# Two-layer decoder step: gate stage with its side work behind the last gate tile, row-wise waits in the mixing tiles, another order in the last output chunks

## The chip, the cores and the metric

The kernel runs on all 8 cores of one Trainium2 chip. Every core computes 128 rows of the prompt and one of the eight samples, and most of the work on the prefix that its rows need (the cores share no results). The time is that of the slowest core, in device microseconds (us); three runs of the kernel before gave 1067.51 to 1077.72 us, median 1069.82 us.

## The reference

Two layers, each `x = x + Mixer(RMSNorm(x))`, and a final RMSNorm, for a prompt of 1024 rows and 8 samples of 4 new rows, at width 1024, all in float32.

```python
# layer 0: causal pooling with windows 2, 4, 8, 16, one per group of 512 channels
u, z = split(rmsnorm(x) @ w_in_pool)                        # 2048 each
pooled = windowed_mean(u) - u                               # by group
y = concat(pooled[g] @ mix[g] for g in range(4)) * scale * silu(z)
x = x + y @ w_out_pool
# layer 1: forgetting attention, 16 heads of 64
q, k, v, z, f = split(rmsnorm(x) @ w_in_attn)               # 1024 each, f 16
logf = log_sigmoid(f + b_f); c = cumsum(logf)
p = softmax(q.k / 8 + c[t] - c[s], causal)                  # samples: over 4096 cached rows too, by a page table
x = x + ((p @ v) * silu(z)) @ w_out_attn
y = rmsnorm(x) * final_norm
```

Outputs are y, the last 15 rows of u, and the new rows of k, v and logf.

## The kernel before

Channels lie on the partitions, the 1032 token columns (1024 of the prompt, 4 of the sample, 4 of padding) along the free axis, in three blocks of 344. Every float32 operand of a product is cut into a high part, rounded to the matmul's float32r, and a low part, the rest: `h_hi`/`h_lo`, `y_hi`/`y_lo`, `po_hi`/`po_lo`, `w_hi`/`w_lo`. A product is three matmuls: high by high, high by low, low by high.

**Weights** come in chunks of 512 KB in the order of the list `CH`. For each, SP issues the load into a slot as soon as the slot's last tile is done, ACT casts it to `w_hi` (L654), and POOL, or DVE for the few chunks in `VECTOR_LOWS`, subtracts it to `w_lo` (L564, L1369). PE waits for the low part of a chunk (`wait_low`) before its tile.

**Five programs**, one for each engine, are written out by hand. An engine works strictly in the order of its program and waits on semaphores; the wait stands in its queue, and everything behind it waits too.

**Layer 0** goes over four groups g of 512 channels. For each there are four u tiles (72 matmuls), pooled on DVE by `pool_tile`, which ends with `po_hi` and `po_lo` of one row of four (L1319, L1323) and counts `dve_po`; four z tiles; four m tiles (36 matmuls, over the four pooled rows); and four o chunks, each with four tiles of 18 matmuls that are added into x (`add_out`, L1349). A tile takes one of two PSUM halves in turn (`tile_start` waits until that half is emptied, `tile_free`). `mix_tile` empties an m tile (L1336) and splits the result into `y_hi` (L1342) and `y_lo` (L1343); `dve_y` counts the low parts. The chunk ("o", 3, 2) comes right behind the last m tile: its first two tiles are done together, row by row. During the last two o chunks ACT and DVE already form `h_hi` and `h_lo` of layer 1 (`norm_tile`, L661, and `norm_low`, L1241), each x row as soon as it has its last add, and POOL sums the squares (L571).

**Layer 1** begins with the first value chunks (`first_values`), the norm factor and the forget values. Then come 8 query tiles and 8 gate tiles, q and g, for the core's own 132 columns only: 16 matmuls each (L849), in six PSUM banks in turn. DVE empties each by three instructions (L1536, L1537, L1538 for gates), and counts `own_free`. ACT, in order, casts a chunk and then applies the gate function to the gate tile four chunks back (L711), for which it waits for the eviction. Between gate tiles, DVE also makes the low parts of gate chunks 0, 3 and 6 (`low`), the forget operations (`forget_rows`, five instructions on 128x144, L1455 to L1459, behind gate tile 0) and the query copies (`sample_queries`, 16 small copies into `q_bd`, L1497, and two into `q_n`, behind gate tile 4). `mask_rows` comes behind all. The next tile on PE is value tile (1,0), 72 matmuls; its bank half is that of gate tiles 4 to 6, so it waits until gate tile 6 is emptied. Behind it on PE stand the forget transposes (`forget_back`, which waits for `forget_rows`), value tile (1,1), and from then on value tiles in turn with scores of the samples (`unit_scores`, L958) against cached keys that POOL gathers (`key_rows`). SP stores the forget values behind the load of value chunk (1,0); POOL waits for that store before it clears `ckq` and begins to gather. Then come k tiles, the attention and the output product.

Of the kernel before, what the change touches and what calls it, by code (L numbers as in the profile page):

```python
# [25 lines left out]
P = 128  # L26
NCORES = 8
DM, SEQ, NQ, PW = 1024, 1024, 4, 2048
KT = DM // P
TT = SEQ // P  # L30
T = 1032
# [194 lines left out]
def build(nc, x_t, state_t, weights, small_w, b_forget, consts, pad, cache_k, cache_v, cache_logf, pages, pages_gu,  # L226
# [3 lines left out]
    with ExitStack() as ctx:  # L230
# [10 lines left out]
        def sem(name):  # L241
            return ctx.enter_context(nc.semaphore(name))
# [150 lines left out]
        def thirds(row):  # L393
# [21 lines left out]

        dve_cst, dve_po, act_z, dve_y, dve_c, dve_pool = (
            sem(n) for n in ("dve_cst", "dve_po", "act_z", "dve_y", "dve_c", "dve_pool"))

# [68 lines left out]
        def sync_program(sp):  # L487
# [27 lines left out]
            for n in range(2, len(CH)):  # L515
# [6 lines left out]
                if CH[n] == ("g", 0, 7):  # L522
# [7 lines left out]
                    sp.dma_start(sel[:, :], consts[0:NH, C_SEL:C_TM]).then_inc(ld_sel, 16)  # L530
                if CH[n] == ("v", 1, 0):
                    sp.wait_ge(dve_lf, 3)
                    sp.dma_start(logf_out, lf[0][:, :, :]).then_inc(st_lf, 16)
# [264 lines left out]
        def tensor_program(pe):  # L798
# [203 lines left out]
            for n, c in enumerate(CH):  # L1002
# [30 lines left out]
                elif kind == "m":  # L1033
                    pe.wait_ge(dve_po, 4 * g + 4)
                    row_tile(c, n, po_hi, po_lo, 4)
                elif c == ("o", NG - 1, 2):

                    halves = [tile_start(c + (j,)) for j in range(2)]
                    for k in range(2):
                        pe.wait_ge(dve_y, 4 * g + 3 + k)  # L1040
                        for j, half in enumerate(halves):
                            mm = row_step(half, n, y_hi, y_lo, 2, k, P * j, 512)
                            if k == 1:
                                mm.then_inc(tile_done[half], 1)
# [177 lines left out]
        def vector_program(dve):  # L1222
# [109 lines left out]
            def mix_tile(g, d):  # L1332
# [6 lines left out]
                if (g, d) == (0, 0):  # L1339

                    dve.wait_ge(st_dec, 32)
                link(V.tensor_copy(y_hi[:, d % 2, :], t1[:, 0:T]))  # L1342
                V.tensor_tensor(y_lo[:, d % 2, :], t1[:, 0:T], y_hi[:, d % 2, :].bitcast(F32), ALU.subtract).then_inc(dve_y, 1)  # L1343
# [39 lines left out]
            for n in range(N_MIX):  # L1383
# [24 lines left out]
                elif i < 2 or g == NG - 1:  # L1408
                    for j in range(4):
                        add_out(c, j)  # L1410
                        if c == ("o", NG - 1, 2) and j >= 2:
                            norm_low(1, j - 2)
                        if c == ("o", NG - 1, 3) and j < 2:
                            norm_low(1, 2 + j)
            for k in range(4, KT):
                norm_low(1, k)
# [115 lines left out]
            for f in range(KT):  # L1532
# [6 lines left out]
                low(CH_AT[key] + 3)  # L1539
                if f == 0:  # L1540
                    forget_rows()
                if f == 4:
                    sample_queries()
            mask_rows()

            def sample_decay_rows():
# [308 lines left out]
```

## Time and profile before

| | us |
|---|---|
| median of 3 runs | 1069.82 |
| the profiled execution | 1069.16 |
| its span on the slowest core (core 4) | 1067.3 |
| spans of the eight cores | 1058.1 to 1067.3 |
| PE busy | 1011.0 (95%) |
| DVE busy | 571.4 (54%) |
| POOL busy | 334.9 (31%) |
| ACT busy | 204.1 (19%) |

The times in the trace count from the start of the span. An engine's row in a timeline gives start, duration, engine, line, operation and tiles; what stands in brackets is the idle time before it and what ended it. A row of busy time by stretch gives the stretch and its length, then for PE, PE's weight loads, DVE, ACT and POOL the busy time and the number of instructions, then the granted share of the TensorE clock on the mean, the busy share of the DMA engines, and GB/s.

### The profile page before, as it was taken

To read this page: it belongs to the slowest core of one execution; us is meant where nothing else is said; L and a number is where in the kernel's file an instruction comes from. 1 tells how busy PE (TensorE), PEld (TensorE's weight loads), DVE (VectorE), ACT (ScalarE), POOL (GpSimd) and SP (SyncE) were. 2 spreads that over 40 slices of the span, in tenths; PEclk is the share of its full clock that TensorE was granted. 3 is DMA by queue.
4 is the path that set the end of the run, shared out by engine and by line. 5 is a ranking of instruction groups with operands and counts; after the bars stand their busy time and mean duration, and the time that the engine had idled before them with its cause. 6 is when DMAs were issued, how large, how long until landed. Compare 5 with 4: busy or idle time off the path is not lost.

```text
span 1067.3 us, 16218 instructions; the slowest of 8 cores (1058.1 to 1067.3 us)
## 1 busy us (share of the span) xinstructions
PE 1011.0 (95%) x7258; PEld 955.1 (89%) x7258; DVE 571.4 (54%) x794; ACT 204.1 (19%) x258; POOL 334.9 (31%) x185
## 2 busy tenths in 40 slices
PE   4989999999999999999999999997799999999987
PEld 4889999999999999999999999897799898884556
DVE  5797333573333694334695335859476530015675
ACT  5400201000201000201000203445000011003542
POOL 5621313211313211313111313748345614423221
PEclk9899999999999999999999999999899999999999
DMA  8112111111112111112111111156278634558110
GB/s 255 35 30 51 50 50 60 40 36 45 50 50 60 40 41 41 49 50 60 40 40 40 50 51 52 50 177 202 59 235 246 216 113 126 177 179 225 65 39 22
DMA packets 29023, 93.29 MB, mean 87 GB/s; under 512 B 3413, under 2 KB 5749, under 8 KB 28794
## 3 DMA queue, kind: packets, MB, share of 16 engines
q1 hardware_dynamic: 19194, 58.22, 18.0%
q0 software_dynamic: 9328, 33.84, 10.5%
q8 instruction: 57, 0.93, 0.4%
q10 hardware_dynamic: 432, 0.19, 0.1%
q14 instruction: 12, 0.10, 0.0%
HBM read 90.04 MB, written 2.20 MB: 86 GB/s over the span
## 4 chain that ended last, share of the span: by engine, by line
PE 79%; DVE 12%; DMA 1%; issue 1%; ACT 1%; POOL 1%; DVEq 0%
PE ps L820 61%; PE ps L894 2%; PE ps L895 2%; PE ps L896 2%; PE ps L1074 2%; PE ps L849 2%; PE ps L981 2%; PE ps L958 1%; DVE pp_nm L1639 1%; DMA k_raw<-in_cache_k,k_idx 1%; DVE x L1349 1%; PE ps L1117 1%; PE ps L1082 1%; DVE hl L1241 1%; DVE po_lo L1323 1%
## 5 line engine op out<-in xcount | busy, mean ns | idle before, releaser
L564 POOL TENSOR_TENSOR w_lo<-w_raw,w_hi 128x1024 fp32r<-128x1024 f32 (+2 forms) x98 | 225.8, 2314 | 584.5 <-ACT w_hi L654 584.5
L820 PE MATMUL ps<-hl,w_hi 128*128 128x344 f32 (+1 forms) x1920 | 361.3, 324 | 21.4 <-DVE hl L1241 15.8
L820 PEld LDWEIGHTS ps<-hl,w_hi 128*128 128x128 f32 x1920 | 313.6, 190 | 33.3 <-issue 30.9
L820 PE MATMUL ps<-hl,w_lo 128*128 128x344 f32 (+1 forms) x960 | 204.9, 322 | 0.3 <-issue 0.3
L654 ACT CAST w_hi<-w_raw 128x1024 fp32r<-128x1024 f32 (+2 forms) x105 | 101.5, 974 | 457.5 <-DMA w_raw<-in_weights 457.4
L820 PEld LDWEIGHTS ps<-hl,w_lo 128*128 128x128 f32 x960 | 162.3, 190 | 0.6 <-issue 0.6
L1349 DVE TENSOR_TENSOR x<-x,ps 128x1032 f32<-128x1032 f32 x64 | 78.5, 1229 | 65.8 <-PE ps L820 65.3
L820 PE MATMUL ps<-y_hi,w_hi 128*128 128x344 f32 (+1 forms) x384 | 81.7, 321 | 3.7 <-DVE x L1349 2.2
L820 PE MATMUL ps<-y_lo,w_hi 128*128 128x344 f32 (+1 forms) x384 | 81.1, 320 | 0.0
L820 PE MATMUL ps<-y_hi,w_lo 128*128 128x344 f32 (+1 forms) x384 | 81.0, 319 | 0.0
L894 PE MATMUL ps<-w_hi,hl 128*128 128x256 f32 (+1 forms) x240 | 69.6, 290 | 7.8 <-DVE z_t L1538 7.4
L1330 DVE TENSOR_TENSOR t<-ps,r_bc 128x1032 f32<-128x1032 f32 x16 | 19.7, 1232 | 94.9 <-PE ps L820 94.9
L820 PEld LDWEIGHTS ps<-y_hi,w_hi 128*128 128x128 f32 x384 | 63.6, 188 | 5.9 <-DVE x L1349 4.1
L895 PE MATMUL ps<-w_lo,hl 128*128 128x256 f32 (+1 forms) x240 | 68.7, 286 | 0.0
L896 PE MATMUL ps<-w_hi,hl 128*128 128x256 f32 (+1 forms) x240 | 68.4, 285 | 0.0
L820 PEld LDWEIGHTS ps<-y_hi,w_lo 128*128 128x128 f32 x384 | 64.1, 188 | 0.0
L820 PEld LDWEIGHTS ps<-y_lo,w_hi 128*128 128x128 f32 x384 | 63.9, 188 | 0.0
L695 ACT ACTIVATE t<-t 128x1032 f32<-128x1032 f32 x16 | 17.1, 1068 | 239.1 <-DVE t L1330 239.1
L1336 DVE SCALAR_TENSOR_TENSOR t<-ps,par,t 128x1032 f32<-128x1032 f32 x16 | 20.7, 1293 | 66.9 <-PE ps L820 66.9
L1604 DVE TENSOR_TENSOR k_all<-ps,r_bc 128x1032 f32<-128x1032 f32 x8 | 9.8, 1228 | 85.4 <-PE ps L820 85.4
L894 PEld LDWEIGHTS ps<-w_hi,hl 128*128 128x128 f32 x240 | 46.4, 193 | 9.3 <-issue 8.8
L1241 DVE SCALAR_TENSOR_TENSOR hl<-x,par,hl 128x1032 fp32r<-128x1032 f32 x16 | 46.0, 2918 | 5.7 <-ACT hl L661 5.7
(228 smaller groups left out, 1352.4 us busy)
## 6 DMA issues: line engine op xcount, KB each, us to landing
w_raw<-in_weights SPq DMA_DIRECT2D x86, 512.0 KB, 5.5
x<-in_x_t SPq DMA_DIRECT2D x8, 516.0 KB, 16.0
w_raw<-in_weights SPq DMA_DIRECT2D x16, 256.0 KB
s_sb<-decay SPq DMA_DIRECT2D x1, 1024.0 KB, 7.3
w_raw<-in_weights SPq DMA_DIRECT2D x2, 408.0 KB
out_k<-k_all SPq DMA_DIRECT2D x1, 528.0 KB, 20.9
out_y<-out_g SPq DMA_DIRECT2D x2, 264.0 KB, 2.1
k_raw<-in_cache_k,k_idx POOLq DMA_INDIRECT x32, 6.1
```

The lines of the kernel that those rows point to most:

```text
L564: nc.gpsimd.tensor_tensor(w_lo[s][:, 0:width], w_raw[s][:, 0:width], w_hi[s][:, 0:width].bitcast(F32), ALU.subtract).then_inc(pool_wl, 1)
L654: nc.scalar.copy(w_hi[s][:, 0:width], w_raw[s][:, 0:width]).then_inc(act_wh, 1)
L820: mm = nc.tensor.matmul(out, w, a[b], start=first and i == 0, stop=last and i == 2)
L849: mm = nc.tensor.matmul(ps[:, own_bank(key), 0:2 * OWN].rearrange("p (h t) -> p h t", h=2), w[:, c], both(k), start=k == 0 and w is w_hi[s ...
L894: nc.tensor.matmul(out, high, w_hi[s][:, c], start=k == 0, stop=False)
L895: nc.tensor.matmul(out, high, w_lo[s][:, c], start=False, stop=False)
L896: mm = nc.tensor.matmul(out, low, w_hi[s][:, c], start=False, stop=k == KT - 1)
L981: mm = nc.tensor.matmul(b7[32 * j:32 * j + 16, 0:256], turned_rows(p // 8)[:, p % 4, c:c + 4, :].rearrange("p c q -> p (c q)"), v_pg[PAGE_ ...
L1074: nc.tensor.matmul(ps[:, score_bank(r) + b, :], q_t[rows, f, 0:P], k_all[rows, f, 512 * b:512 * b + 512], start=True, stop=False, tile_pos ...
L1241: V.scalar_tensor_tensor(h_lo[:, k, :], x[:, k, :], par[:, W_G + KT * n + k:W_G + KT * n + k + 1], h_hi[:, k, :].bitcast(F32), ALU.mult, A ...
L1336: freed(V.scalar_tensor_tensor(thirds(t1[:, 0:T]), half_ps(TILE[key][0]), par[:, col:col + 1], thirds(t2[:, 0:T]), ALU.mult, ALU.mult), key)
L1349: freed(V.tensor_tensor(row, row, half_ps(TILE[key][0]), ALU.add), key)
```

## The change

Four edits. (1) `forget_rows` and `sample_queries` leave the loop over the gate tiles and stand behind it, with `mask_rows` between them; SP's store of the forget values goes behind the load of value chunk (1,1). (2) The m tiles wait for their pooled rows one by one instead of for all four at the start. (3) The first two tiles of ("o", 3, 2) do the high parts of their second row for both tiles, then the low parts for both; a new semaphore `dve_yh` counts the high parts. (4) One norm low part, of x row 3, moves from between the last adds to behind them.

```diff
+                if CH[n] == ("v", 1, 1):      # was ("v", 1, 0)
                     sp.wait_ge(dve_lf, 3)
                     sp.dma_start(logf_out, lf[0][:, :, :]).then_inc(st_lf, 16)
...
                 elif kind == "m":
-                    pe.wait_ge(dve_po, 4 * g + 4)
-                    row_tile(c, n, po_hi, po_lo, 4)
+                    row_tile(c, n, po_hi, po_lo, 4, lambda k: pe.wait_ge(dve_po, 4 * g + k + 1))
                 elif c == ("o", NG - 1, 2):
                     halves = [tile_start(c + (j,)) for j in range(2)]
-                    for k in range(2):
-                        pe.wait_ge(dve_y, 4 * g + 3 + k)
+                    pe.wait_ge(dve_y, 4 * g + 3)
+                    for j, half in enumerate(halves):
+                        row_step(half, n, y_hi, y_lo, 2, 0, P * j, 512)
+                    w, s = (w_hi, w_lo), SLOT[n]
+                    pe.wait_ge(dve_yh, 4 * g + 4)
+                    for low in range(2):
+                        if low:
+                            pe.wait_ge(dve_y, 4 * g + 4)
                         for j, half in enumerate(halves):
-                            mm = row_step(half, n, y_hi, y_lo, 2, k, P * j, 512)
-                            if k == 1:
+                            at = slice(512 + P * j, 512 + P * j + P)
+                            for part in w[:2 - low]:
+                                for b, (first, width) in enumerate(BLOCKS):
+                                    mm = nc.tensor.matmul(half_ps(half)[:, b, 0:width], part[s][:, at],
+                                                          (y_lo if low else y_hi)[:, 1, first:first + width],
+                                                          start=False, stop=low == 1)
+                            if low:
                                 mm.then_inc(tile_done[half], 1)
...
-                link(V.tensor_copy(y_hi[:, d % 2, :], t1[:, 0:T]))
+                V.tensor_copy(y_hi[:, d % 2, :], t1[:, 0:T]).then_inc(dve_yh, 1)
+                dve.wait_ge(dve_yh, 4 * g + d + 1)
...
-                        if c == ("o", NG - 1, 3) and j < 2:
-                            norm_low(1, 2 + j)
-            for k in range(4, KT):
+                        if c == ("o", NG - 1, 3) and j == 0:
+                            norm_low(1, 2)
+            for k in range(3, KT):
                 norm_low(1, k)
...
                 low(CH_AT[key] + 3)
-                if f == 0:
-                    forget_rows()
-                if f == 4:
-                    sample_queries()
+            forget_rows()
             mask_rows()
+            sample_queries()
```

## Rows read from the trace of the kernel before

**Rows 1.** The page, busy time by engine; then busy time from 764 to 964 us.

```profile
PE 1011.0 (95%) x7258; PEld 955.1 (89%) x7258; DVE 571.4 (54%) x794; ACT 204.1 (19%) x258; POOL 334.9 (31%) x185
...
764.00:964.00 200.00, 197.12 (x1872) 177.91 (x1870) 75.70 (x114) 16.41 (x19) 85.73 (x72) 1.00 0.58 180
```

**Rows 2.** Waits of PE, whole span: us in total, times, longest.

```profile
PE ps L894 <- DVE z_t L1538: 7.4, 1, 7.4
...
PE ps L820 <- issue: 2.9, 3, 1.6
PE ps L849 <- DVE w_lo L1369: 2.6, 2, 1.3
...
PE ps L820 <- DVE t L1336: 1.6, 1, 1.6
```

**Rows 3.** Busy time and granted clock (PEclk) by stretch, core 4, columns as above.

```profile
64.00:70.00 6.00, 4.71 (x22) 4.74 (x23) 5.90 (x7) 2.33 (x2) 2.63 (x1) 0.72 0.11 43
...
752.00:758.00 6.00, 5.52 (x27) 5.55 (x28) 1.27 (x6) 2.16 (x4) 0.00 (x0) 0.53 0.00 0
754.00:756.00 2.00, 2.00 (x11) 2.00 (x11) 0.00 (x0) 0.16 (x1) 0.00 (x0) 0.50 0.00 0
758.00:760.00 2.00, 2.00 (x19) 2.00 (x18) 0.00 (x0) 0.00 (x0) 0.00 (x0) 1.00 0.04 8
```

**Rows 4.** Timeline of DVE, gate stage.

```profile
732.97 2.48 DVE L1455 TENSOR_TENSOR lf<-lf,lf 128x144 f32<-128x144 f32 x1
...
741.11 1.85 DVE L1538 TENSOR_TENSOR z_t<-z_t,r_bc 128x132 f32<-128x132 f32 x1
742.89 7.26 DVE L1497 COPY q_bd<-q_t 32x32 f32<-32x32 f32 x16
...
752.08 0.30 DVE L1538 TENSOR_TENSOR z_t<-z_t,r_bc 128x132 f32<-128x132 f32 x1
```

**Rows 5.** Timeline of PE: gate tile 6 and value tile (1,0).

```profile
740.60 0.39 PE L849 MATMUL ps<-hl,w_hi 128*128 128x264 f32 x1 [1.34 <-DVE w_lo L1369]
...
752.48 0.55 PE L894 MATMUL ps<-w_hi,hl 128*128 128x256 f32 x1 [7.39 <-DVE z_t L1538]
```

**Rows 6.** Timeline of POOL, 716 to 775 us.

```profile
717.96 17.33 POOL L564 TENSOR_TENSOR w_lo<-w_raw,w_hi 128x1024 fp32r<-128x1024 f32 x6 [2.31 <-ACT w_hi L654]
740.20 7.32 POOL L564 TENSOR_TENSOR w_lo<-w_raw,w_hi 128x1024 fp32r<-128x1024 f32 x3 [4.91 <-ACT w_hi L654]
...
772.25 4.75 POOL L564 TENSOR_TENSOR w_lo<-w_raw,w_hi 128x1024 fp32r<-128x1024 f32 x2
```

**Rows 7.** Timeline of ACT: gate function of tile 1.

```profile
737.72 0.32 ACT L711 ACTIVATE z_t<-z_t 128x132 f32<-128x132 f32 x1 [6.65 <-DVE z_t L1538]
```

**Rows 8.** Busy time and granted clock, core 3, columns as in rows 1.

```profile
724.00:730.00 6.00, 4.20 (x22) 4.11 (x22) 5.66 (x10) 4.27 (x4) 5.81 (x3) 0.73 0.54 187
```

**Rows 9.** Timeline at m(3,0): PE, then DVE.

```profile
570.04 0.71 PE L820 MATMUL ps<-po_hi,w_hi 128*128 128x344 f32 x3 [1.57 <-issue]
...
568.63 1.30 DVE L1323 TENSOR_TENSOR po_lo<-t,po_hi 128x1024 fp32r<-128x1024 f32 x2
```

**Rows 10.** Timeline of DVE in the last two output chunks.

```profile
655.62 1.23 DVE L1349 TENSOR_TENSOR x<-x,ps 128x1032 f32<-128x1032 f32 x1 [2.28 <-PE ps L820]
...
661.19 3.43 DVE L1241 SCALAR_TENSOR_TENSOR hl<-x,par,hl 128x1032 fp32r<-128x1032 f32 x1
...
675.81 1.23 DVE L1349 TENSOR_TENSOR x<-x,ps 128x1032 f32<-128x1032 f32 x1 [0.29 <-PE ps L820]
676.95 12.19 DVE L1241 SCALAR_TENSOR_TENSOR hl<-x,par,hl 128x1032 fp32r<-128x1032 f32 x4
```

**Rows 11.** Timeline of SP's queue: the forget store.

```profile
736.85 0.34 SPq L533 DMA_DIRECT2D out_logf<-lf  x1
```

**Rows 12.** The page, DMA issues: size, median us to landing.

```profile
w_raw<-in_weights SPq DMA_DIRECT2D x86, 512.0 KB, 5.5
...
out_k<-k_all SPq DMA_DIRECT2D x1, 528.0 KB, 20.9
```

More of the change, by code:

```diff
@@ L414, in build @@
             sem(n) for n in ("act_h", "act_sq", "pool_sq", "dve_h", "dve_v", "act_r", "dve_r"))
-        dve_cst, dve_po, act_z, dve_y, dve_c, dve_pool = (
-            sem(n) for n in ("dve_cst", "dve_po", "act_z", "dve_y", "dve_c", "dve_pool"))
+        dve_cst, dve_po, act_z, dve_yh, dve_y, dve_c, dve_pool = (
+            sem(n) for n in ("dve_cst", "dve_po", "act_z", "dve_yh", "dve_y", "dve_c", "dve_pool"))
         dve_tot, pe_tri, dve_dec, dve_ix = (sem(n) for n in ("dve_tot", "pe_tri", "dve_dec", "dve_ix"))
@@ L530, in sync_program @@
                     sp.dma_start(sel[:, :], consts[0:NH, C_SEL:C_TM]).then_inc(ld_sel, 16)
-                if CH[n] == ("v", 1, 0):
+                if CH[n] == ("v", 1, 1):
                     sp.wait_ge(dve_lf, 3)
```

## The prediction

> **What bounds the kernel.** I read the page first: PE is busy for 95% of the span [rows 1], and the chain that ended last is mostly PE. Only what lets PE start earlier, or keeps its clock up, shortens the run. The waits of PE [rows 2] say where that can be: one of 7.4 us at L894 (the first value tile of group 1, held by an eviction of a gate tile), two of 2.6 us together at L849 for low parts of weights on DVE, 1.6 us at L820 ahead of the first tile of ("o",3,2), and a part of L820's "issue" waits. The granted clock [rows 3] shows what the long one costs besides: from 752 to 758 it is at 0.53 on the mean, so at half level (1.2 of 2.4 GHz) until about 757.6, while PE already works.
>
> **The gate stage, before.** In time order on DVE [rows 4]: low part of gate tile 3 until 733.0, the five instructions of the forget operations from 732.97 to 736.8, evictions of gate tiles 1 to 3 at 0.87 us each, low part of tile 6 from 739.33 to 740.55, eviction of tile 4 until 742.96, the query copies 742.89 to 750.52, and only then the evictions of tiles 5, 6, 7. PE waits 1.34 us for tile 6's low part and starts the value tile at 752.48, right behind the eviction of gate tile 6 (752.08 + 0.30) [rows 5, 4]. Its last gate matmul was issued at 744.9.
>
> Some DVE rows are long for their work: L1538 takes 0.30 us at 752.08, but 1.85 us at 741.11; L1455 takes 2.48 us where its like take 0.31. Each long one ends where an instruction of POOL's low parts ends: POOL runs six back to back until 735.29 and three from 740.20 to 747.52 [rows 4, 6]. So an operation that reads two SBUF operands is held until POOL's current one (2.4 us) is through, and gets in before the next. The Trainium skill, "SBUF — State Buffer", section "SBUF: two separate sides", has this as an exclusive lock on a shared port pair, taken by whoever starts first; by this rule no eviction slips past a running low part, which speaks against part of the gain, and the trace agrees. With it the start of the value tile moves by 6.4 us below, without it by 9.4.
>
> **The gate stage, after**, on the clock of before. Eviction of tile 1: two PSUM reads from 733.05, then the multiply held until 735.3, done 735.5. Tile 2 at 736.35, tile 3 at 737.2 (0.87 us each). ACT, in order: gate function of tile 1 at 735.5 instead of 737.72, cast for tile 6 until 736.8, for tile 7 until 738.1 (1.05 us a cast, [rows 7]). Low part of tile 6: 737.2 to 738.4, so PE, which ends tile 5 at 739.1, does not wait. POOL's low part of tile 7: 738.4 to 740.8; PE does tiles 6 and 7 until 743.1 (1.96 us a tile). POOL goes on with the low parts of the two value chunks, 740.9 to 743.3 and 743.4 to 745.7. The multiplies of tiles 4, 5, 6 are each held by one of these three and end at 740.9, 743.5, 746.0. PE starts the value tile at 746.1 instead of 752.5: **-6.4 us**, 1.3 of it the wait for the low part. Were the evictions not held, PE would start at 743.1: -9.4.
>
> The moved work then stands behind gate tile 7 (evicted at 746.9) and beside the value tile. POOL has no low part left, so: forget operations 5 x 0.31, mask cast 0.22, copies 7.26 + 0.36 less the 2 x 2.2 us for which two of them were held, in all 5.1 us, until 752. The cover is the value tile, 72 matmuls, which ends at 755 to 757. At the held prices of before the same work is 3.9 + 0.2 + 7.6 = 11.7 us, until 758.6, 1.5 to 3.5 us past the cover; that is the upper bound. The forget transposes come behind that tile on PE and need only the first five.
>
> **The clock.** On this core PE works 5.1 us of the value tile at half level (752.5 to 757.6); a stretch at that level passes 11 matmuls in 2 us, at the full level 19 [rows 3], so it loses 5.1 x (1 - 11/19) = 2.1 us. After the change 3.0 us idle remain (743.1 to 746.1). Near ones: around the wait before 65.29 (3.6 us idle) the clock was 0.72 on the mean of 6 us, which is 3.4 us at half level; on core 3, with 1.8 us idle in 724 to 730, it was 0.73, 3.2 us [rows 3, 8]. So I expect it again, for 3.4 us, all of them beside work: 3.4 x (1 - 11/19) = 1.4 us, with 0 and 2.1 as bounds. Change: **-0.7 us**, bounds -2.1 and 0.
>
> **Waits row by row in the mixing tiles.** m(3,0) waits 1.57 us, until the low part of row 3 ends (568.63 + 1.30); rows 0 to 2 were ready at 559.1 [rows 9]. Their 27 matmuls take 4.2 us, from 568.5 to 572.7, and cover row 3: **-1.6 us**. m(0,0) stands behind the wait for `tot`, no other m tile waits [rows 2]. The 48 added waits: the o tiles already wait so, without a gap; 0.
>
> **First tiles of ("o",3,2).** The new order lets high parts go before y_lo is ready. But the 1.6 us wait there is for the bank that L1336 empties, until 650.83; y_hi is ready at 652.07, y_lo at 653.34, and PE comes to row 1 only at 651.09 + 18 x 0.157 = 653.9 [rows 10]. Nothing is saved. It costs something: half 0 was complete after 27 of 36 matmuls, now after 33. The first add starts 6 x 0.157 = 0.94 us later, tile 2, which starts right behind it at 656.90, too, and from its add (1.23 us, until 661.2) on DVE is busy without a pause until 672.6, with PE waiting for each add: **+0.9 us**.
>
> **One low part fewer between the last adds.** norm_low(1,3) stood behind the add that released PE at 672.7; the add after it releases no tile that PE waits for. PE's next start hangs on the last add, at 675.81, which waits for PE [rows 10]. So 0 there. Behind it DVE has five low parts instead of four: 12.19 us [rows 10] become at most 15.3, until 692.3. The high values cover until 689.4, the norm sums and the low ones until 697.4, and low part 7 is wanted at 694; with POOL's sums ended at 688 the last are faster. 0, at most +1.
>
> **Queues.** SP passed v(1,1) behind the forget store, now the store behind v(1,1): that chunk goes out at 735.2 instead of 737.24, but v(2,0), v(2,1) at 749 instead of 742.9 and 745.1 [rows 11]. They are cast on ACT ahead of the gate functions of tiles 6 and 7, wanted much later, and POOL's low part of v(2,0) comes behind the first four key gathers (772.25, about 7 us earlier after) [rows 6]. Margin 10 us. POOL waits for the store before its memset at 764.62; the store goes out at 748.5. Covered. The added semaphore replaces another: 0.
>
> **Sum.** -6.4 - 0.7 - 1.6 + 0.9 + 0 = -7.8 us. Behind it PE is busy for 197 of 200 us [rows 1] and nothing there runs by a time of its own, so the gain arrives whole. The profiled execution took 1069.16 us (span 1067.3 and 1.9 around it), 0.7 below the median of the runs: 1069.16 - 7.8 = **1061.4 us**.
>
> **Rivals.**
> A. The evictions are not held: POOL's low parts come later than I put them, or DVE gets in. PE starts at 743.1 with no idle time and no half level: -9.4 - 2.1 - 1.6 + 0.9 = -12.2, 1057.0 us. For: three evictions at 737 ran in 0.87 us. Against: POOL's queue is full just then. 0.17.
> B. The backlog moves: the moved work costs the held 11.7 us and delays the eviction of value tile (1,0) by up to 3.5 us, for which PE waits before (1,1) as it does 0.38 us now. -4.3, 1064.9 us. Against: POOL is idle. 0.13.
> C. Slower. v(2,0), issued at 749, lands late among the eight cores' loads; POOL stands at its low part with the key gathers of unit 1 behind it, and PE waits in the unit scores. It decides from a landing of 10 + 4.8 us, and beats the gain from 23 us; loads here land in 5.5 us, the slowest transfer on the page took 20.9 [rows 12]. At 26 us it gives +3, 1072 us. 0.03.
> D. The change does not do what it says: something other than forget operations and copies keeps gate tile 6 from its eviction. Then only -1.6 + 0.9, 1068.5 us. Against: they are the rows between. 0.04.
> The forecast has 0.63, with a range of its own from 1059 to 1064 (clock bounds, and one POOL instruction more or less at the norm low part of 661.19, 3.43 against 2.30 us).
>
> **Numbers.** The range takes in A and B: 1056.5 to 1066.5. A measurement of this kernel can tell about 1% from no change, that is 1059.1 and 1080.5. Faster: A and a part of the forecast's lower end, 0.22. Slower by over 1%: the far end of C, 0.02. Within: 0.76.
>
> **What would show it.** L894's wait near 3 us instead of 7.4 and the value tile started 6 us earlier; no wait of L849 before gate tile 6; L1538 long three times; q_bd copies in about 3 us; the "issue" wait before m(3,0) gone; tile ("o",3,2,2) about 1 us behind its bank. It is wrong if the wait at L894 persists, if one appears at L944, L958 or the value tile (1,1), or if PE's half level lasts over 7 us.

## The result, and the profile after

The changed kernel took **1062.88 us** on the median of seven runs (1060.16 to 1064.96), the kernel before 1071.09 us in seven runs beside it (1067.51 to 1085.74). The ratio is **0.992, with a 95% interval from 0.9891 to 0.9948**: 5.6 to 11.7 us faster, between the medians 8.2. The forecast was 1061.4 us, or 7.8 us less than the profiled execution of before. The profiled execution of the changed kernel took 1062.97 us, 6.2 less than that of before (1069.16).

The page of the changed kernel, busy time by engine (to be read beside [rows 1]):

```profile
PE 1011.2 (95%) x7258; PEld 955.1 (90%) x7258; DVE 569.6 (54%) x794; ACT 204.0 (19%) x258; POOL 329.5 (31%) x185
```

The waits of PE in it, core 4 (engine, tile and line, what it waited for: us in total, times, longest), which answer to [rows 2]:

```profile
PE ps L820 <- DVE hl L1251: 13.3, 6, 12.0
PE ps L849 <- DVE w_lo L1380: 5.1, 1, 5.1
...
PE ps L820 <- DVE x L1360: 3.0, 6, 0.9
...
PE ps L894 <- issue: 2.0, 1, 2.0
PE ps L820 <- DVE t L1346: 1.6, 1, 1.6
...
PE ps L820 <- issue: 0.9, 2, 0.5
```

Two more of the kernel before, same core:

```profile
PE ps L820 <- DVE hl L1241: 15.8, 4, 14.9
...
PE ps L820 <- DVE x L1349: 2.2, 5, 0.9
```

The wait of 7.4 us at L894 is 2.0, and of the "issue" waits of L820 the longest, the 1.6 us before m(3,0), is gone (2.9 us in three became 0.9 in two). The wait for `t` has not moved. Two things are new. The wait for adds has grown by 0.8 us and one more time. And L849 waits 5.1 us in one piece for a low part on DVE, where it waited twice for 1.3 before. The second was not foreseen. The longest wait for `hl` is the one ahead of the first matmul of the run, where no edit is at work: it was 2.9 us shorter in this execution. The timeline of PE, core 4, has these waits in their places:

```profile
653.17 0.42 PE L820 MATMUL ps<-y_hi,w_hi 128*128 128x344 f32 x1 [0.85 <-DVE x L1360]
...
727.12 0.59 PE L849 MATMUL ps<-hl,w_hi 128*128 128x264 f32 x1 [5.08 <-DVE w_lo L1380]
...
747.68 0.35 PE L894 MATMUL ps<-w_hi,hl 128*128 128x256 f32 x1 [1.97 <-issue]
```

The first is tile ("o",3,2,2) behind its bank, the second the first gate tile, the third the first value tile of group 1. That value tile starts only 4.8 us earlier than before [rows 5], since the query tiles ahead of the gate tiles took 5.9 us longer on this core; and 2.9 of the 4.8 come from the shorter start of the run.

Cores differ and each has its own zero, so the comparison goes by **stages**: the time from the start of one stage's first matmul to the start of the next one's, from PE's rows of all eight cores, in us, as a mean. "End" is the mean end of the cores. In some runs the cores of a die ran at a lower clock and took some per cent longer: the ratios leave the longest of these out, and of the profiles of e3 and e4 cores 6 and 7, of that of e10 cores 0 to 3 are not read, nor the times of these three kernels (1073.17, 1081.39, and 1082.92 to 1096.20 us). The two kernels were each profiled a second time (e12 and e11 below).

| stage | before | e12, before again | changed | e11, changed again |
|---|---|---|---|---|
| m(0,0) to m(3,0) | 479.5 | 480.3 | 478.3 | 477.9 |
| ("o",3,2) to the first high value tile | 26.06 | 26.06 | 26.99 | 26.99 |
| from there to the first query tile | 31.46 | 31.46 | 31.46 | 31.47 |
| query tiles, to the first gate tile | 17.35 | 18.13 | 19.75 | 20.68 |
| gate tiles, to value tile (1,0) | 26.92 | 26.75 | 19.86 | 19.84 |
| value tile (1,0) | 11.88 | 12.24 | 10.87 | 10.63 |
| from (1,1) to the first k tile | 85.26 | 85.23 | 84.97 | 85.37 |
| end | 1063.3 | 1064.2 | 1056.9 | 1057.2 |

The gate stage and the value tile give back 8.1 us in the first pair. The mixing tiles give 1.2, the new order costs 0.9, and the query stage costs **2.4 us** that the forecast does not have. Up to m(0,0) the two profiles are equal on the mean (88.0 us), though not on core 4 (90.3 and 87.5). The mean end is 6.4 us earlier in the first pair and 7.0 in the second.

The gate stage on DVE, core 4 of the changed kernel (start, duration, line, operation), which answers to [rows 4]:

```profile
740.59 1.84 DVE L1549 TENSOR_TENSOR z_t<-z_t,r_bc 128x132 f32<-128x132 f32 x1
...
743.00 2.22 DVE L1549 TENSOR_TENSOR z_t<-z_t,r_bc 128x132 f32<-128x132 f32 x1
...
745.78 1.80 DVE L1549 TENSOR_TENSOR z_t<-z_t,r_bc 128x132 f32<-128x132 f32 x1
...
748.36 0.30 DVE L1466 TENSOR_TENSOR lf<-lf,lf 128x144 f32<-128x144 f32 x1
...
750.09 2.96 DVE L1508 COPY q_bd<-q_t 32x32 f32<-32x32 f32 x16
```

And POOL in the same stretch, to be laid beside it:

```profile
739.08 3.20 POOL L564 TENSOR_TENSOR w_lo<-w_raw,w_hi 128x1024 fp32r<-128x1024 f32 x1 [3.34 <-ACT w_hi L654]
...
742.68 4.76 POOL L564 TENSOR_TENSOR w_lo<-w_raw,w_hi 128x1024 fp32r<-128x1024 f32 x2 [0.39 <-ACT w_hi L654]
```

The multiplies of gate tiles 4, 5 and 6 end at 742.4, 745.2 and 747.6, each at or just behind the end of a low part of POOL (742.3, about 745.1, 747.4), and the value tile starts at 747.68, behind the third. The forget operations run at 0.3 us each and the copies in 2.96 us, since POOL has ended.

### The profile page after: what moved, and what is told of

It reads as the page before. It is cut to its first block, busy times and chain, and to the rows that moved or that the text cites. A ratio compares the mean times of both kernels' runs of the same rounds, so it can differ in the third digit from the quotient of the medians.

```text
span 1061.1 us, 16218 instructions; the slowest of 8 cores (1052.1 to 1061.1 us)
## 1 busy us (share of the span) xinstructions
PE 1011.2 (95%) x7258; PEld 955.1 (90%) x7258; DVE 569.6 (54%) x794; ACT 204.0 (19%) x258; POOL 329.5 (31%) x185
## 3 DMA queue, kind: packets, MB, share of 16 engines
q1 hardware_dynamic: 19194, 58.22, 17.6%
## 4 chain that ended last, share of the span: by engine, by line
PE 83%; DVE 9%; DMA 2%; issue 1%; ACT 1%; POOL 0%; DVEq 0%
PE ps L820 64%; PE ps L849 3%; PE ps L894 2%; PE ps L896 2%; PE ps L895 2%; PE ps L1084 2%; PE ps L981 2%; PE ps L958 1%; DVE pp_nm L1648 1%; DMA k_raw<-in_cache_k,k_idx 1%; DVE x L1360 1%; PE ps L1127 1%; PE ps L1092 1%; DVE hl L1251 1%; PE ps L924 1%
## 5 line engine op out<-in xcount | busy, mean ns | idle before, releaser
L564 POOL TENSOR_TENSOR w_lo<-w_raw,w_hi 128x1024 fp32r<-128x1024 f32 (+2 forms) x98 | 223.4, 2287 | 594.4 <-ACT w_hi L654 594.2
L820 PE MATMUL ps<-hl,w_hi 128*128 128x344 f32 (+1 forms) x1920 | 361.8, 324 | 18.7 <-DVE hl L1251 13.3
L820 PEld LDWEIGHTS ps<-hl,w_hi 128*128 128x128 f32 x1920 | 313.5, 190 | 31.4 <-issue 27.7
L820 PE MATMUL ps<-hl,w_lo 128*128 128x344 f32 (+1 forms) x960 | 205.4, 322 | 0.4 <-issue 0.4
L820 PEld LDWEIGHTS ps<-hl,w_lo 128*128 128x128 f32 x960 | 162.5, 190 | 0.8 <-issue 0.8
L820 PE MATMUL ps<-y_hi,w_hi 128*128 128x344 f32 x378 | 80.5, 321 | 4.6 <-DVE x L1360 3.0
L820 PE MATMUL ps<-y_lo,w_hi 128*128 128x344 f32 x378 | 79.9, 320 | 0.0
L820 PE MATMUL ps<-y_hi,w_lo 128*128 128x344 f32 x378 | 79.8, 320 | 0.0
L894 PE MATMUL ps<-w_hi,hl 128*128 128x256 f32 (+1 forms) x240 | 68.6, 286 | 2.4 <-issue 2.0
L820 PEld LDWEIGHTS ps<-y_hi,w_hi 128*128 128x128 f32 x378 | 62.6, 188 | 6.9 <-DVE x L1360 5.0
L820 PEld LDWEIGHTS ps<-y_hi,w_lo 128*128 128x128 f32 x378 | 63.1, 188 | 0.0
L820 PEld LDWEIGHTS ps<-y_lo,w_hi 128*128 128x128 f32 x378 | 63.0, 188 | 0.0
L894 PEld LDWEIGHTS ps<-w_hi,hl 128*128 128x128 f32 x240 | 45.4, 189 | 3.9 <-issue 3.3
L1308 DVE TENSOR_TENSOR u_sb<-ps,r_bc 128x1032 f32<-128x1032 f32 x15 | 18.4, 1227 | 55.1 <-PE ps L820 55.1
```

What stands on the lines that cost most here:

```text
L564: nc.gpsimd.tensor_tensor(w_lo[s][:, 0:width], w_raw[s][:, 0:width], w_hi[s][:, 0:width].bitcast(F32), ALU.subtract).then_inc(pool_wl, 1)
L820: mm = nc.tensor.matmul(out, w, a[b], start=first and i == 0, stop=last and i == 2)
L894: nc.tensor.matmul(out, high, w_hi[s][:, c], start=k == 0, stop=False)
```

## The experiments

For each run the stages tell more than its single time, since one edit is worth less than two runs of one kernel differ by.

**e1, the gate stage alone** (edit 1, in the kernel before):

```diff
-                if CH[n] == ("v", 1, 0):
+                if CH[n] == ("v", 1, 1):
...
-                if f == 0:
-                    forget_rows()
-                if f == 4:
-                    sample_queries()
+            forget_rows()
             mask_rows()
+            sample_queries()
```

> The kernel before with edit (1) alone: forget operations and query copies behind the gate tiles, the store behind v(1,1). Theory T (this edit is the gain; DVE's side work kept gate tile 6 from its eviction): from the first gate matmul to the first matmul of value tile (1,0) 27 us become 19 to 20.5, value tile (1,0) takes 10 to 11.7 instead of 11.4 to 12.4, the other stages keep their lengths; in all -7 to -8 us, ratio 0.993. Rival R (the gain comes from the other three edits as much, or the stage of the query tiles before it grows by what is gained): ratio 0.996 or more.

Measured: gate stage 19.90 us, value tile 11.18, all stages ahead of the query tiles as before. The ratio to the kernel before is 0.9891 (0.9831 to 0.9951). Its wait at L894, core 4:

```profile
PE ps L894 <- DVE z_t L1538: 2.5, 1, 2.5
```

So this one edit carries the result: 7.0 us in its stage and 0.7 in the value tile. The mean end is 1055.9 us, 1.0 before that of all four edits, since only one core has a long query stage (see e11): the other three edits add nothing that the end shows. The four runs behind the ratio lie at 1060.48 to 1061.82 us, those of before beside them at 1068.69 to 1081.93, so its middle value does not put e1 ahead of the changed kernel.

**e2, the changed kernel without the new order.** Edit 3 is undone on PE:

```diff
+                    for k in range(2):
+                        pe.wait_ge(dve_y, 4 * g + 3 + k)
                         for j, half in enumerate(halves):
-                            at = slice(512 + P * j, 512 + P * j + P)
...
+                            mm = row_step(half, n, y_hi, y_lo, 2, k, P * j, 512)
```

> The changed kernel with the order of the first two tiles of ("o",3,2) as before. Theory T (the new order only makes the first add later): the stretch from the first matmul of ("o",3,2) to the first of the value high parts goes from 27.0 us back to 26.1, everything else stays, ratio to before about 0.001 better than that of the changed kernel (0.992). Rival R (the order saves a wait elsewhere, or changes nothing): the stretch stays at 27.0 or grows.

Measured: the stage from ("o",3,2) is 26.07 us again, 0.92 less than with the edit, and the gate stage stays at 20.06. The ratio is 0.9911 (0.9859 to 0.9963). The times cannot tell it from the changed kernel, the stage can.

**e3, the row-wise waits alone** (edit 2):

```diff
-                    pe.wait_ge(dve_po, 4 * g + 4)
-                    row_tile(c, n, po_hi, po_lo, 4)
+                    row_tile(c, n, po_hi, po_lo, 4, lambda k: pe.wait_ge(dve_po, 4 * g + k + 1))
```

> The kernel before with the row-wise waits of the mixing tiles alone. Theory T: the wait of 1.57 us before m(3,0) is gone, the stretch from the first matmul of m(0,0) to the first of m(3,0) is 478.0 instead of 479.6 us on every core, no other m tile gains or loses. Rival R: the time comes back in the eviction chain behind (m(3,0) to ("o",3,2) over 81.1), or the 48 added waits show as a longer stretch.

Measured: m(0,0) to m(3,0) in 477.8 to 478.0 us on five of cores 0 to 5, where before had 479.5 to 479.7 on seven of its eight; core 1 took 478.7, with 3.4 us at half level right behind m(0,0). From m(3,0) to ("o",3,2) it is 80.98 us, before 81.06: nothing comes back there. The timeline of PE, core 4, at the start of m(3,0):

```profile
563.09 0.64 PE L820 MATMUL ps<-hl,w_lo 128*128 128x344 f32 x3
563.56 0.63 PE L820 MATMUL ps<-po_hi,w_hi 128*128 128x344 f32 x3
```

The first matmul on pooled rows follows the last of the z tile with no bracket behind it: nothing waits, where [rows 9] had 1.57 us. Later rows of the same tile have none either, so row 3 was ready in time.

**e4, the new order alone** (edit 3):

```diff
-                    for k in range(2):
-                        pe.wait_ge(dve_y, 4 * g + 3 + k)
+                    pe.wait_ge(dve_y, 4 * g + 3)
+                    for j, half in enumerate(halves):
+                        row_step(half, n, y_hi, y_lo, 2, 0, P * j, 512)
+                    pe.wait_ge(dve_yh, 4 * g + 4)
...
```

> The kernel before with edit (3) alone, the order of the first two tiles of ("o",3,2) and its semaphore. Theory T: +0.9 us in the stretch from ("o",3,2) to the value high parts (26.1 to 27.0), nothing elsewhere. Rival R: the longer stretch of the changed kernel comes from the norm low part that was moved (edit 4), then this one stays at 26.1.

Measured: 26.99 us instead of 26.06. The timeline of PE, core 2:

```profile
649.26 0.71 PE L820 MATMUL ps<-y_hi,w_hi 128*128 128x344 f32 x3 [1.59 <-DVE t L1347]
...
654.04 1.10 PE L1051 MATMUL ps<-y_lo,w_hi 128*128 128x344 f32 x6
656.00 0.74 PE L820 MATMUL ps<-y_hi,w_hi 128*128 128x344 f32 x3 [0.85 <-DVE x L1361]
```

The wait ahead of the first tile is what it was, since it is for the bank. The low parts of both halves stand together at 654.04, so the first add starts late, and the next tile waits 0.85 us for it.

**e5, multiplies deferred.** A bank is given back after the second PSUM read; the multiply of gate tiles 0 to 4 follows with its own semaphore, those of tiles 5 to 7 come behind the last eviction. The new order of ("o",3,2) is out as in e2:

```diff
-                link(V.tensor_tensor(z_t[:, f, :], z_t[:, f, :], src[:, OWN:2 * OWN], ALU.add))
-                freed(V.tensor_tensor(z_t[:, f, :], z_t[:, f, :], r_own, ALU.mult), key)
+                freed(V.tensor_tensor(z_t[:, f, :], z_t[:, f, :], src[:, OWN:2 * OWN], ALU.add), key)
+                if f < 5:
+                    taken(key)
+                    V.tensor_tensor(z_t[:, f, :], z_t[:, f, :], r_own, ALU.mult).then_inc(dve_gz, 1)
                 low(CH_AT[key] + 3)
...
+            for f in range(5, KT):
+                V.tensor_tensor(z_t[:, f, :], z_t[:, f, :], r_own, ALU.mult).then_inc(dve_gz, 1)
```

> The changed kernel with the old order of ("o",3,2), and in the gate loop the bank is released by the second instruction (the last that reads it), with the third, the multiply by the norm factor, left for behind the loop for gate tiles 5 to 7; the gate functions wait for the multiplies. Theory T (what is left of the wait before value tile (1,0) is the multiplies, each held by a running low part of POOL): from the first gate matmul to value tile (1,0) 17.3 to 18.3 us instead of 20, the wait there under 0.6 us, value tile (1,0) to (1,1) 10.1 to 10.4 on every core, because the clock stays up; 2.5 to 3 us less than without this edit, ratio to before 0.988. Rival R (PE waits there for the low parts of the value chunks or for DVE's time as such): 19.5 or more.

Measured: **1056.34 us** (1055.42 to 1058.32), ratio 0.9885 (0.9866 to 0.9903). The gate stage is 17.96 us, the value tile 10.1 on each of the eight cores. A multiply can still be held, but no bank waits for it. That of gate tile 4 on DVE, core 4:

```profile
734.50 1.84 DVE L1541 TENSOR_TENSOR z_t<-z_t,r_bc 128x132 f32<-128x132 f32 x1
```

The waits of PE, core 3, its slowest (lines stand one further down):

```profile
PE ps L850 <- DVE w_lo L1370: 5.5, 1, 5.5
...
PE ps L850 <- POOL w_lo L565: 1.7, 2, 1.2
```

No wait of the value tile is left. In the gate tiles 1.7 us for POOL's low parts themselves remain. This version is the fastest here. The mean end is 1049.6 us, 5.5 before that of e2, which lacks only this edit. The stages give 2.1 us (gate) and 0.2 (value tile) of it to the edit, a little less than the 2.5 to 3 expected. The rest lies where the edit is not at work: 1.3 up to m(0,0), 0.9 in the query stage (one long core, not two), 0.8 behind value tile (1,1).

**e6, the low parts late.** The changed kernel, with POOL's low parts of both value chunks held until gate tile 7 is evicted:

```diff
             for n in range(N_MIX + 3, CH_AT["v", 2, 0]):
+                if n == CH_AT["v", 1, 0]:
+                    wait_out(pool, ("g", 0, KT - 1))
                 low(n)
```

> The changed kernel, with POOL's low parts of the two value chunks held back until gate tile 7 is emptied. Theory T (a running low part of POOL holds the multiply): the multiplies of gate tiles 5 and 6 take 0.3 us instead of about 2, and both tiles are emptied before PE is through with tile 7; PE then waits for POOL's low part, about 3 us, so the stage is 20 to 21 us long. Rival R (the multiplies are long for another reason, as DVE's own queue or the reading of PSUM): they stay near 2 us.

Measured: gate stage 21.72 us, value tile 11.90. Timeline of DVE, core 7:

```profile
742.77 1.59 DVE L1551 TENSOR_TENSOR z_t<-z_t,r_bc 128x132 f32<-128x132 f32 x1
...
744.93 0.29 DVE L1551 TENSOR_TENSOR z_t<-z_t,r_bc 128x132 f32<-128x132 f32 x1
...
747.74 2.33 DVE L1469 TENSOR_TENSOR lf<-lf,lf 128x144 f32<-128x144 f32 x1
750.10 2.36 DVE L1470 TENSOR_TENSOR lf<-lf,lf 128x144 f32<-128x144 f32 x1
```

POOL's low part of gate chunk 7, same core:

```profile
741.83 2.38 POOL L564 TENSOR_TENSOR w_lo<-w_raw,w_hi 128x1024 fp32r<-128x1024 f32 x1 [5.67 <-ACT w_hi L656]
```

The waits of PE, same core:

```profile
PE ps L896 <- POOL w_lo L564: 3.6, 1, 3.6
```

The holds went with the low parts: the multiply of gate tile 6 (744.93) takes 0.29 us where it took 1.80, and of the forget operations, free in the changed kernel, two are now held, for 2.33 and 2.36. Nothing about the multiplies was altered, only POOL's time. Two points of the expectation missed: the multiply of gate tile 5 (742.77) was still held, for 1.59 us, since the low part of gate chunk 7 ran until 744.2, and the stage is 0.7 us longer than the 21 at most. PE then pays 3.6 us for the late low part, so this is no way to gain.

**e7, the forget operations alone behind the gate tiles,** and **e8, the query copies alone:**

```diff
-                if CH[n] == ("v", 1, 0):
+                if CH[n] == ("v", 1, 1):
...
-                if f == 0:
-                    forget_rows()
                 if f == 4:
                     sample_queries()
+            forget_rows()
             mask_rows()
```

> The kernel before with the forget operations alone moved behind the gate loop (and the store behind v(1,1)); the query copies stay behind gate tile 4. Theory T: the wait for the low part of gate tile 6 goes, the copies are still held twice; first gate matmul to value tile (1,0) 24 to 25 us instead of 26.9. Rival R (the copies are the whole matter): 26.9 or 25.6 (the low part's wait alone).

```diff
                 if f == 0:
                     forget_rows()
-                if f == 4:
-                    sample_queries()
             mask_rows()
+            sample_queries()
```

> The kernel before with the query copies alone moved behind the gate loop; the forget operations stay behind gate tile 0. Theory T: the evictions of tiles 5 and 6 follow that of tile 4, each held by one low part; the stage is 21.5 to 22.5 us long instead of 26.9. Without any holding it would be 19.2. The two moves alone then add up to more than both together gain (2.4 + 4.8 against 7.0). Rival R: the copies give less than the forget operations.

Measured: gate stage 24.81 us (e7) and 22.07 (e8), against 26.92 before and 19.90 with both moved. The waits of PE at the value tile, core 4 of e7, then core 1 of e8:

```profile
PE ps L894 <- DVE z_t L1538: 7.1, 1, 7.1
```

```profile
PE ps L894 <- DVE z_t L1538: 2.7, 1, 2.7
```

The forget operations alone are worth 2.1 us, the copies alone 4.9, both 7.0. The shares add up, so neither move hides the other. Without the forget operations the wait at L894 hardly falls (7.1): PE only comes to it earlier. The copies are what it waits for.

**e9, `forget_ratio` too behind the gate tiles,** in the kernel of e5. This goes for the long query stage:

```diff
...
                 low(CH_AT[key] + 3)
-                if f == 3:
-                    forget_ratio()
             taken(("q", 0, KT - 1))
...
-            forget_rows()
+            forget_ratio()
             mask_rows()
             sample_queries()
+            forget_rows()
```

> The kernel of e5 (both low parts of value chunks behind, no new order for ("o",3,2)), and in it forget_ratio() moved from between the query tiles to behind the gate tiles, ahead of the query copies, with forget_rows() last; ScalarE's third Ln goes to gate tile 5. Theory (the long query stage, 22 us on some cores of every kernel run, comes from the three DVE operations of forget_ratio that POOL's low parts hold for 2.3 us each, so that the low part of gate chunk 0 is late and PE waits 5 us at L849): the stage from first query tile to first gate tile is 16 to 18 us on all eight cores, no wait of L849 of 5 us, and the mean end of the cores is 0 to 2 us earlier than e5's 1049.6 us; v(1,0) to v(1,1) may grow from 10.1 to 12 us, because the forget operations then end later beside the value tile. Rival 1 (the low part is late for another reason, for instance a transfer that lands late): one to four cores again show 21 us or more in this stage. Rival 2 (the moved operations are held at their new place): v(1,0) to v(1,1) is 13 us or more, and the mean end is later than e5's.

What it is about shows in the changed kernel. Timeline of DVE, core 4, query stage:

```profile
715.18 2.31 DVE L1458 TENSOR_SCALAR lf<-lf 128x144 f32<-128x144 f32 x1
717.53 2.32 DVE L1459 TENSOR_SCALAR lf<-lf 128x144 f32<-128x144 f32 x1
719.88 2.38 DVE L1460 TENSOR_TENSOR lf<-lf,lf 128x144 f32<-128x144 f32 x1
...
724.46 2.61 DVE L1380 TENSOR_TENSOR w_lo<-w_raw,w_hi 128x1024 fp32r<-128x1024 f32 x1
```

POOL in the same stretch:

```profile
714.96 7.14 POOL L564 TENSOR_TENSOR w_lo<-w_raw,w_hi 128x1024 fp32r<-128x1024 f32 x3 [1.57 <-ACT w_hi L654]
```

Three small operations are held by three low parts back to back. Two evictions of query tiles and the low part of gate chunk 0 stand behind them, and that low part, which ends at 727.07 (2.61 us instead of the 1.2 of its like), is what PE waits 5.08 us for. In the profile of before only the third of these operations was held, on the same core:

```profile
717.45 0.24 DVE L1447 TENSOR_SCALAR lf<-lf 128x144 f32<-128x144 f32 x1
717.72 0.24 DVE L1448 TENSOR_SCALAR lf<-lf 128x144 f32<-128x144 f32 x1
717.99 2.53 DVE L1449 TENSOR_TENSOR lf<-lf,lf 128x144 f32<-128x144 f32 x1
```

Measured in e9: the query stage takes 15.7 to 17.6 us on all eight cores, mean 16.64, and the wait of 5 us is on none. Theory upheld, rival 1 out. But the value tile takes 11.35 us instead of 10.11. The waits of PE, core 0:

```profile
PE ps L945 <- DVE lf L1460: 1.5, 1, 1.5
```

The forget transposes now wait for `forget_rows`, which ends 1.5 us too late. The time is 1057.87 us, ratio 0.9896 (0.9862 to 0.9931), no better than e5, and the mean end (1051.7 us) is 2.1 later, not 0 to 2 earlier: here the expectation missed. Of these 2.1, query stage to value tile give 0.3; 1.1 come before m(0,0) and 0.7 between the first k tile and the attention, in stages that the edit does not touch.

**e10, the norm low part alone** (edit 4):

```diff
-                        if c == ("o", NG - 1, 3) and j < 2:
-                            norm_low(1, 2 + j)
-            for k in range(4, KT):
+                        if c == ("o", NG - 1, 3) and j == 0:
+                            norm_low(1, 2)
+            for k in range(3, KT):
```

> The kernel before with edit 4 alone: the norm low part (1,3) goes behind the last output add. Theory: no stage changes. From the first tile of ("o",3,2) to the first high value tile 26.1 us, from there to the first query tile 31.5 us, the query copies and the gate stage as in the kernel before (26 to 27.5 us from the first gate tile to the first value tile of group 1). Rival: the step to the first query tile grows by up to 1 us, because the five low parts end later and PE waits for one.

Measured on cores 4 to 7: 26.0 to 26.1 us, 31.5 us, and 26.0 to 26.3 in the gate stage. The edit costs nothing and gives nothing; the rival is out.

**e11, the changed kernel again, and e12, the kernel before again,** to count long query stages (21 us or more).

> The changed kernel again, with nothing altered, to see how often its query stage is long. If the length is a matter of how transfers land in a given execution, between one and four of the eight cores show 21 us or more, and not the same ones as in the first profile (there three cores); if the change itself causes it, three or more cores and the same ones. All other stages within 0.5 us of the first profile: 19 to 21 us in the gate stage, 27.0 us from the first tile of ("o",3,2) to the first high value tile.

> The kernel before again, with nothing altered, for the share of long query stages (21 us or more). So far 0 of 8 cores in its own profile, 5 of 40 in the kernels that equal it up to this stage, and 8 of 16 in the two profiles of the changed kernel. Theory (whether the stage is long depends on how the second query weights land and not on the change): two to four of eight cores are long. Rival (the change makes it more frequent): none or one is long. A count between leaves it open.

Measured: in e11 five cores of eight have 21 us or more (0, 1, 2, 4, 5; in the first profile it was 0, 4, 5), in e12 one, core 7. Its waits of PE:

```profile
PE ps L894 <- DVE z_t L1538: 7.4, 1, 7.4
PE ps L849 <- DVE w_lo L1369: 5.1, 1, 5.1
```

So the kernel before has this wait too, and then carries both. Over the profiles (e9 apart), cores with a long query stage:

| kernels | cores | long | load of ("q",0,4) late | long among these |
|---|---|---|---|---|
| as before up to this stage (before, e1, e7, e8, e12, and e10 with edit 4 alone) | 48 | 6 | 19 | 6 |
| with edits 2, 3 or 4 in part (e2 to e5) | 32 | 7 | 19 | 7 |
| with all of them (changed, e6, e11) | 24 | 12 | 20 | 12 |

"Late" means that ACT's cast of chunk ("q",0,4), which waits for that chunk's load, starts 4.1 us or more behind the first query tile. All 25 long stages are among the 58 late ones, none among the 46 early ones. e11's count is one above the band given for chance, its cores 0, 4 and 5 are long again, and e12's count is the rival's. So the long stage is more frequent in the changed kernel, 12 of 24 cores against 6 of 48, and the change is the likely cause; but the 24 cores are only three executions, and how it does so is open. The load lands later relative to PE (on the mean 4.6 us behind the first query tile against 3.9 in the others). It is not issued later: SP issues it 2.1 us ahead of that tile on every core of both kernels and of e11 and e12, so the difference is in the transfer. No run took the loads apart.

## Why the prediction was right or wrong

**The total** came out: 7.8 us forecast, 8.2 between the medians, inside the interval. So close an agreement is in part luck. The measured 1062.88 us are 1.5 above the forecast, and the median of before rose by 1.3 from its first three runs to all seven. By the mean end of the cores the change gave 6.4 to 7.0 us. It was not right in every step, and two misses went opposite ways.

**Gate stage: -6.4 forecast, -7.1 on the mean, -7.0 on core 4** (27.6 to 20.6). The mechanism is the one worked out: multiplies held three times (1.84, 2.22, 1.80), the value tile right behind the third, the copies in 2.96 us, the forget operations unheld, nothing past the cover. e6 shows the hold by moving POOL's work, and e5 its price: with no multiply ahead of the bank the gate stage is 2.1 us shorter than in e2, and the value tile is at 10.1. The wait at L894 was to be near 3 us; it was 2.0 on core 4, 2.8 on core 3, and between 0.5 and 3.2 on the eight.

**The low part of gate tile 6** no longer makes PE wait at its old place. The gain is inside the stage above.

**The clock: -0.7 forecast, -1.0 on the mean, but elsewhere than forecast on core 4.** There the value tile has no half level at all. Busy time and granted clock by stretch, core 4 of the changed kernel (columns as in [rows 3]):

```profile
724.00:727.00 3.00, 0.00 (x0) 0.00 (x0) 2.96 (x5) 2.57 (x3) 2.95 (x2) 0.89 0.49 168
727.00:730.00 3.00, 2.88 (x13) 2.88 (x14) 2.90 (x6) 0.26 (x1) 2.29 (x1) 0.50 0.00 0
...
730.00:732.00 2.00, 2.00 (x11) 2.00 (x11) 1.29 (x5) 0.00 (x0) 0.00 (x0) 0.50 0.00 0
...
734.00:736.00 2.00, 2.00 (x18) 2.00 (x18) 1.83 (x4) 0.07 (x1) 1.75 (x1) 1.00 0.48 133
...
748.00:751.00 3.00, 3.00 (x28) 3.00 (x27) 2.77 (x13) 0.00 (x0) 0.00 (x0) 1.00 0.02 7
```

After the 5 us idle in the query stage the clock is at 0.50 until past 732, and at 748 at 1.00. Cores 0 and 5 are alike; core 1 had 3.4 us at half level at the first gate tiles. On all of these the value tile took 10.1 us, behind waits of 0.5 to 2.0 us. The other four (2, 3, 6, 7) have the half level at the value tile, for 3.4 us as forecast, and need 11.6 to 11.7: 1.5 us for it, against 1.4 worked out. Before, core 4 needed 12.4, so 2.3, against 2.1 worked out.

**Row-wise waits: -1.6 forecast, -1.7 measured** where no half level falls into the stage (479.5 to 477.8, or 479.7 to 478.0 us; e3, and six cores of the changed kernel). The mean fell by only 1.2, since cores 0 and 5 had 3.4 us at half level right behind m(0,0). **New order: +0.9 forecast, +0.93 measured** (e4, and e2 from the other side). **Norm low part: 0, at most +1; measured 0** (e10; in the changed kernel the five took 12.64 us, from 673.24, against the 15.3 allowed). **Queues:** the store went out at 750.06, with v(2,0) and v(2,1) behind it at 750.45, near the 748.5 and 749 forecast. No wait at L944 came of it. L958 waits for `kt` on three cores (0.4 to 1.1 us), as it did before (0.4 to 0.8), and the stage from (1,1) to the first k tile is no longer (84.97 against 85.26 us).

**The step that failed** is the one that was not priced: the sum took every stage between the norm and the gate tiles as unchanged, and "the gain arrives whole". The query stage gained 2.4 us on the mean (5.9 on core 4), a wait of 5.1 us of L849. The signs to watch named L849 only for gate tile 6. Its cause was in view: a held operation of the same kind, 2.53 us, stood in the timeline of before in that stage, and the forecast used the rule only in the stage that the diff touches. The gate stage and the clock gave 1.0 us more than forecast and so took back part of it; between the profiled executions, on which the sum was built, the difference is 6.2 us and not 7.8. Of these 6.2 on core 4, 2.9 come from the shorter start of that execution and not from the change.

The forecast also stated the hold too narrowly, for operations that read two SBUF operands. L1458 and L1459 above read one and were held 2.31 and 2.32 us. The Trainium skill, "SBUF — State Buffer", section "SBUF: two separate sides", counts operations in a two-port mode beside those with two SBUF inputs among the ones that take the shared pair; by its section "Who interferes with whom" a `tensor_scalar` or a copy can enter such a mode, and this trace agrees.

**The rivals.** A (not held) did not happen, but e5 builds it: 1056.34 us measured against 1057.0 worked out, which hold 0.9 for the order that e5 leaves out. On core 4 its gate stage is 9.4 us shorter than before (27.6 to 18.2) and the value tile 2.3, where A has 9.4 and 2.1. B (backlog behind the value tile): the wait before value tile (1,1) is 0.38 us as before. C (slower by a late load): it did not come, as the stage behind (1,1) shows (84.97 us against 85.26). D (something else keeps the tile): refuted by e7 and e8, which give 2.1 and 4.9 of the 7.0 us.

## What to carry to other kernels

Where an engine's small operations sit between evictions and are held by another engine's long ones, moving them behind the last eviction can gain more than their own time. Here it gained 2.1 us for the forget operations (1.5 us unheld, 3.9 held) and 4.9 for the copies (3.3 unheld, 7.6 held): less than the held time, since the evictions that move up are then held themselves. Then take the held step itself out of what frees the bank: giving the PSUM bank back after its last PSUM read, with the multiply later, gave 2.1 us more in that stage. And once a rule of holding is found, look through every stage for it, above all ahead of the stage that is changed: there one hold became three on cores where a load landed late.

## What the runs showed of the hardware

Operations of 0.2 to 0.3 us on 128x144 took 2.3 to 2.5 us beside POOL's 2.4 us subtractions, two SBUF inputs or one. While POOL ran three low parts back to back, DVE got three such operations through, one for each; so a chain of small operations cost one POOL instruction each. When POOL's instructions were moved, the holds moved to whatever DVE did then (e6).

At the value tile waits of 0 to 3.6 us can be compared, over the profiles of the changed kernel, e11, e1, e2, e6 and e8. With 0 to 2.2 us idle the granted clock stayed at the full level on all 12 such cores. With 2.4 to 3.2 us it fell to half level on 20 of 28, for 3.4 us on 19 of them (core 3 of the changed kernel: 2.8 us idle, 3.4 us at half level), and stayed at the full level on the other 8, five of them in e2. With the 3.6 us of e6 it fell on all eight. So near 2.7 us the cost of a wait, 0 or about 1.5 us, is not told by its length alone. An earlier half level does not prevent it: cores 0 and 4 of e8 had waited 5.4 to 5.5 us in the query stage, and fell again behind 2.7 us at the value tile. Core 4 of the changed kernel kept its clock there after a wait of 1.97 us.

A long query stage cost 2.8 us in the changed kernel (52.2 us from the first query tile to value tile (1,1), against 49.4 on the cores without it), where the wait at the value tile became shorter (0.5 to 2.0 us on the three long cores, 1.6 to 3.2 on the others). In e5, where no such wait is left, it cost 6.6 (51.6 on its one long core against 45.0).
